# Seven-product quads: running sums copied inside PSUM, another product order, weight sums made by VectorE

### What is the reference?

```python
def rmsnorm(x, w):
    xf = x.astype(jnp.float32)
    y = xf * lax.rsqrt(jnp.mean(xf * xf, axis=-1, keepdims=True) + EPS)
    return (y * w.astype(jnp.float32)).astype(x.dtype)

def swiglu(x, w_gate, w_up, w_down):
    return (jax.nn.silu(x @ w_gate) * (x @ w_up)) @ w_down
...
        u = rmsnorm(h, ffn1_pre_norm[i])
        h = h + 0.5 * rmsnorm(swiglu(u, ffn1_w_gate[i], ffn1_w_up[i], ffn1_w_down[i]), ffn1_post_norm[i])
        ... (attention and mLSTM mixer)
        u = rmsnorm(h, ffn2_pre_norm[i])
        h = h + 0.5 * rmsnorm(swiglu(u, ffn2_w_gate[i], ffn2_w_up[i], ffn2_w_down[i]), ffn2_post_norm[i])
```

### What does the change do?

The weight sums go from GpSimd to VectorE. The order of the seven products becomes: the first on slot 0, two on slot 2 (T1, T2), one on slot 1, two on slot 3 (T3, and v), the last on slot 1 (T4). ScalarE makes four copies of 128x256 in a quad: three from one PSUM bank to another, on which later products then accumulate, and one to `scratch`. VectorE takes finished banks out with the scaling (gate) or the multiplication by the gate (up) in the same operation for the left half of the tokens; for the right half it adds the copy in `scratch`, and one operation per quad (`close_dve`) scales or multiplies.

```diff
-        FREED = (1, 5, 6, 7)
+        FREED = (1, 7, 3, 6)
+        ORDER = (0, 2, 3, 1)
...
-            product(0, 0, P, *v(0, 0), 0, 0, True)
-            weights(1)
-            product(1, 0, 2 * P, *v(1, 0), 1, 0, True)
+            product(0, 0, P, *v(0, 0), 0, True)
             weights(2)
             own.wait(pe, "t_lo", T1 + 1)
-            product(2, 0, P, *T(T1), 2, 1, True)
+            product(2, 0, P, *T(T1), 2, True)
+            own.wait(pe, "t_lo", T2 + 1)
+            copied(1)
+            product(2, 4 * P, P, *T(T2), 0, False)
+            weights(1)
+            product(1, 0, 2 * P, *v(1, 0), 1, False)
             weights(3)
-            own.wait(pe, "t_lo", T2 + 1)
-            own.wait(pe, "rcopy", 6 * i + (3 * q + 1 - 6 * LEADS))
-            product(3, 0, P, *T(T2), 0, 0, False)
+            own.wait(pe, "t_lo", T3 + 1)
+            copied(3)
+            product(3, 0, P, *T(T3), 0, False)
+            product(3, 4 * P, P, *v(1, 1), 3, False)
             own.wait(pe, "t_lo", T4 + 1)
-            product(1, P, 2 * P, *T(T4), 2, 0, False)
-            own.wait(pe, "t_lo", T3 + 1)
-            own.wait(pe, "rcopy", 6 * i + (3 * q + 2 - 6 * LEADS))
-            product(2, 4 * P, P, *T(T3), 0, 0, False)
-            product(3, 4 * P, P, *v(1, 1), 3, 0, True)
+            copied(4)
+            product(1, P, 2 * P, *T(T4), 2, False)
...
+        def sum_dve(dve, qd, e):
...
+                nc.vector.tensor_tensor(S1, A21, A22, ALU.add).then_inc(own["s_dve"], 1)
+                nc.vector.tensor_tensor(S3, A11, A21, ALU.subtract).then_inc(own["s_dve"], 1)
+                own.wait(dve, "s_dve", 4 * qd + 1)
+                nc.vector.tensor_tensor(S2, S1, A11, ALU.subtract).then_inc(own["s_dve"], 1)
+            else:
+                own.wait(dve, "s_dve", 4 * qd + 3)
+                nc.vector.tensor_tensor(S4, A12, S2, ALU.subtract).then_inc(own["s_dve"], 1)
+
+        def left_dve(dve, qd, m):
+            q, p = qd % 2, LEADS + qd // 2
+            psum = B[4 - 4 * q + (1, 2)[m]][:, t0]
+            own.wait(dve, "mm", 7 * qd + (4, 7)[m])
+            if q == 0:
+                nc.vector.tensor_tensor(scratch[:, m, t0], psum, r_b[:, t0], ALU.mult).then_inc(own["post"], 1)
+            else:
+                own.wait(dve, "silu_done", p + 1)
+                nc.vector.tensor_tensor(prod[:, 2 * p + m, t0], psum, scratch[:, m, t0], ALU.mult).then_inc(own["post"], 1)
+
+        def right_dve(dve, qd, m):
+            q = qd % 2
+            psum = B[4 - 4 * q + (3, 0)[m]][:, t0]
+            own.wait(dve, "mm", 7 * qd + (6, 5)[m])
+            own.wait(dve, "rcopy", 4 * qd + 4)
+            nc.vector.tensor_tensor(scratch[:, 2 * q + m, t1], psum, r5(q), ALU.add).then_inc(own["post"], 1)
+
+        def close_dve(dve, qd):
+            q, p = qd % 2, LEADS + qd // 2
+            own.wait(dve, "post", POST0 + 4 * qd + 4)
+            X = scratch[:, 2 * q:2 * q + 2, t1]
+            if q == 0:
+                nc.vector.tensor_tensor(X, X, r_b[:, None, t1].broadcast_to([P, 2, 256]), ALU.mult).then_inc(own["gate_scaled"], 1)
             else:
...
+                nc.vector.tensor_tensor(prod[:, 2 * p:2 * p + 2, t1], X, scratch[:, 0:2, t1], ALU.mult).then_inc(own["prod_ready"], 1)
...
             for qd in range(QUADS):
-                posts_dve(dve, qd, 0)
                 group_lo(dve, qd + 1, 0)
-                posts_dve(dve, qd, 1)
-                group_lo(dve, qd + 1, 1)
-                posts_dve(dve, qd, 2)
+                sum_dve(dve, qd + 1, 0)
+                sum_dve(dve, qd + 1, 1)
                 group_lo(dve, qd + 1, 2)
+                left_dve(dve, qd, 0)
+                right_dve(dve, qd, 1)
+                right_dve(dve, qd, 0)
                 if qd == QUADS - 1:
                     plo_dve(dve, 0)
-                posts_dve(dve, qd, 3)
                 group_lo(dve, qd + 1, 3)
-                if qd % 2 == 0:
-                    gate_scale_dve(dve, LEADS + qd // 2)
-                else:
-                    prod_dve(dve, LEADS + qd // 2)
+                left_dve(dve, qd, 1)
+                close_dve(dve, qd)
+                group_lo(dve, qd + 1, 1)
...
-        def r_copy_act(act, qd, e):
-
-            if qd >= 2 and e == 0:
-                own.wait(act, "prod_ready", LEADS + qd // 2)
-            own.wait(act, "mm", 7 * qd + (1, 4, 6)[e])
...
+        def copy_act(act, qd, e):
+
+            b = 4 - 4 * (qd % 2)
+            own.wait(act, "mm", 7 * qd + (1, 2, 3, 5)[e])
+            src = B[b + 2 if e == 1 else b][:, t0]
+            dst = (B[b + 1][:, t0], r5(qd % 2), B[b + 3][:, t0], B[b + 2][:, t0])[e]
+            nc.scalar.activation(dst, src, ACT.Copy).then_inc(own["rcopy"], 1)
...
             for qd in range(QUADS):
-                r_copy_act(act, qd, 0)
+                copy_act(act, qd, 0)
                 group_hi(act, qd + 1, 0)
                 if qd % 2 == 1:
                     silu_act(act, LEADS + qd // 2)
-                r_copy_act(act, qd, 1)
-                group_hi(act, qd + 1, 1)
-                r_copy_act(act, qd, 2)
+                copy_act(act, qd, 1)
+                copy_act(act, qd, 2)
                 group_hi(act, qd + 1, 2)
                 if qd == QUADS - 1:
                     phi_act(act, 0)
+                copy_act(act, qd, 3)
                 group_hi(act, qd + 1, 3)
+                group_hi(act, qd + 1, 1)
...
-            for qd in range(QUADS):
-                A11, A12, A21, A22 = raw_blocks(qd % 2)
-                S1, S3, S2, S4 = (wsum[:, a, :, :] for a in range(4))
...
```

More of the change, by code:

```diff
@@ L683, in block_build @@
         PAIRS = NI - LEADS
-        PER = {"mm": 14 * PAIRS, "post": 8 * PAIRS, "rcopy": 6 * PAIRS, "s_sum": 8 * PAIRS, "s_hi": 8 * PAIRS,
+        PER = {"mm": 14 * PAIRS, "post": 8 * PAIRS, "rcopy": 8 * PAIRS, "s_dve": 8 * PAIRS, "s_hi": 8 * PAIRS,
                "s_lo": 8 * PAIRS, "lead_out": 4 * LEADS, "gate_scaled": NI, "silu_done": NI, "prod_ready": NI, "phi": KF,
@@ L727, in pair_tiles @@
         def pair_tiles(p):
-            return lead_tiles(p) if p < LEADS else scratch[:, :, :]
+            return lead_tiles(p) if p < LEADS else scratch
         def split_slot(tile, k):
@@ L756, in sp_prog @@
                         qd = 2 * (i - LEADS - 1) + j // 2
-                        own.wait(sp, "s_sum", 4 * qd + 4)
-                        own.wait(sp, "s_lo", 4 * qd + 2)
+                        own.wait(sp, "s_dve", 4 * qd + 4)
+                        own.wait(sp, "s_lo", 4 * qd + 4)
                     sp_load(sp, i, j)
@@ L772, in block_pe, with product @@
             b = 4 - 4 * q
-            def product(g, off, step, a_hi, a_lo, bank, half, start):
+            def product(g, off, step, a_hi, a_lo, bank, start):
                 s = (N + g) % RING
@@ L778, in product @@
                     whi, wlo = w_hi[:, s, c:c + P], w_lo[:, s, c:c + P]
-                    o = B[b + bank][:, 256 * half:256 * half + 256]
+                    o = B[b + bank][:, 0:256]
                     nc.tensor.matmul(o, whi, a_hi(kk), start=(start and kk == 0), stop=False, skip_group_check=True)
@@ L785, in weights, with copied @@
             def weights(g):
-                own.wait(pe, "s_lo", 8 * i + (4 * q + g + 1 - 8 * LEADS))
+                own.wait(pe, "s_lo", 8 * i + (4 * q + ORDER.index(g) + 1 - 8 * LEADS))
+            def copied(c):
+                own.wait(pe, "rcopy", 8 * i + (4 * q + c - 8 * LEADS))
             def v(half, t):
@@ L861, in gate_scale_dve @@
         def gate_scale_dve(dve, p):
-            if p < LEADS:
-                own.wait(dve, "lead_out", 4 * p + 2)
-            else:
-                own.wait(dve, "post", POST0 + 4 * (2 * (p - LEADS) + 1))
-            G = pair_tiles(p)[:, 0:2, :]
+            own.wait(dve, "lead_out", 4 * p + 2)
+            G = lead_tiles(p)[:, 0:2, :]
             nc.vector.tensor_tensor(G, G, r_b[:, None, :].broadcast_to([P, 2, S]), ALU.mult).then_inc(own["gate_scaled"], 1)
         def prod_dve(dve, p):
[L872 to L875, removed]
+            own.wait(dve, "lead_out", 4 * p + 4)
             own.wait(dve, "silu_done", p + 1)
-            X = pair_tiles(p)
+            X = lead_tiles(p)
             nc.vector.tensor_tensor(prod[:, 2 * p:2 * p + 2, :], X[:, 0:2, :], X[:, 2:4, :], ALU.mult).then_inc(own["prod_ready"], 1)
@@ L891, in group_ap @@
             return wsum[:, 2 * g - 4:2 * g - 2, :, :].rearrange("p a k c -> p (a k c)"), slice(0, CH)
+        S1, S2, S3, S4 = (wsum[:, a, :, :] for a in range(4))
         def group_hi(act, qd, g):
             if qd == QUADS:
-                hi_upto(act, DN + g)
+                if g == 0:
+                    hi_upto(act, DN)
                 return
@@ L900, in group_hi @@
             else:
-                own.wait(act, "s_sum", 4 * qd + 2 * g - 2)
+                own.wait(act, "s_dve", 4 * qd + g + 1)
             if qd == 0:
@@ L912, in group_lo @@
             if qd == QUADS:
```

(58 more changed lines are left out.)

### Where does the old version spend its time?

The page is one execution under the profiler, slowest core; times in us unless marked ns, Lnnn a source line. Parts: engine busy times, 40 slices in busy tenths (PEclk is TensorE's granted clock), DMA queues, the critical chain, the costliest instruction groups (busy, mean ns, idle before and its releaser), DMA issues.

```text
span 1246.6 us, 17852 instructions
## 1 busy us (share of the span) xinstructions
PE 1190.0 (95%) x6860; PEld 1023.1 (82%) x6860; DVE 854.9 (69%) x1165; ACT 572.5 (46%) x885; POOL 397.4 (32%) x255
## 2 busy tenths in 40 slices
PE   9999899899999999999999999999998998999998
PEld 8889898888888886657887888788988988888887
DVE  6988878873334797765567873798888787333584
ACT  6544444443234636566343632654443444232473
POOL 6457657600002300000112102447657562000245
PEclk9999999989998999999999999999999999999998
DMA  6322323232332232111522233323323224223211
GB/s 212 102 74 95 101 70 99 101 102 102 101 92 54 66 108 64 45 41 35 153 85 69 85 102 101 101 70 100 101 70 98 84 85 135 91 95 101 101 35 68
DMA packets 101855, 112.00 MB, mean 90 GB/s; under 512 B 15294, under 2 KB 91678, under 8 KB 101542
## 3 DMA queue, kind: packets, MB, share of 16 engines
q1 hardware_dynamic: 97542, 109.18, 28.2%
q10 hardware_dynamic: 4256, 2.12, 0.6%
HBM read 108.12 MB, written 3.16 MB: 89 GB/s over the span
## 4 chain that ended last, share of the span: by engine, by line
PE 69%; DVE 14%; issue 8%; ACT 7%; DMA 1%; SPq 0%; POOL 0%; DVEq 0%; ACTq 0%
PE bank L303 14%; PE bank L305 13%; PE bank L304 13%; PE bank L780 4%; PE bank L782 4%; PE bank L781 4%; DVE w_lo L920 3%; DVE scratch L868 3%; DVE prod L878 3%; ACT w_hi L908 3%; PE bank L626 2%; PE bank L620 2%; PE bank L621 2%; ACT scratch L883 1%; PE bank L310 1%
## 5 line engine op out<-in xcount | busy, mean ns | idle before, releaser
L337 DVE TENSOR_TENSOR w_lo<-w_raw,w_hi 128x1024 fp32r<-128x1024 f32 x121 | 156.2, 1297 | 180.8 <-ACT w_hi L330 180.4
L330 ACT ACTIVATE w_hi<-w_raw 128x1024 fp32r<-128x1024 f32 x121 | 126.2, 1054 | 197.4 <-PE bank L305 191.5
L780 PE MATMUL bank<-T_hi,w_hi 128*128 128x256 f32 x576 | 170.2, 295 | 42.2 <-ACT scratch L1043 42.2
L781 PE MATMUL bank<-T_lo,w_hi 128*128 128x256 f32 x576 | 166.0, 288 | 0.0
L782 PE MATMUL bank<-T_hi,w_lo 128*128 128x256 f32 x576 | 165.9, 288 | 0.0
L780 PEld LDWEIGHTS bank<-T_hi,w_hi 128*128 128x128 f32 x576 | 113.6, 197 | 48.8 <-ACT scratch L1043 48.7
L303 PE MATMUL bank<-T_hi,w_hi 128*128 128x512 f32 x352 | 138.0, 392 | 4.2 <-DVE w_lo L337 4.2
L304 PE MATMUL bank<-T_lo,w_hi 128*128 128x512 f32 x352 | 137.6, 391 | 0.0
L305 PE MATMUL bank<-T_hi,w_lo 128*128 128x512 f32 x352 | 137.5, 391 | 0.0
L303 PE MATMUL bank<-v_hi,w_hi 128*128 128x512 f32 x328 | 132.8, 405 | 0.0
L305 PE MATMUL bank<-v_hi,w_lo 128*128 128x512 f32 x328 | 128.2, 391 | 0.0
(11 more groups left out here) (312 smaller groups left out, 2703.8 us busy)
## 6 DMA issues: line engine op xcount, KB each, us to landing
w_raw<-in_ffn_w_up SPq DMA_DIRECT2D x44, 512.0 KB, 3.9
w_raw<-in_ffn_w_down SPq DMA_DIRECT2D x44, 512.0 KB, 3.5
w_raw<-in_ffn_w_gate SPq DMA_DIRECT2D x43, 512.0 KB, 4.2
w_raw<-in_w_in SPq DMA_DIRECT2D x32, 512.0 KB, 3.6
w_raw<-in_w_out SPq DMA_DIRECT2D x8, 512.0 KB, 3.4
w_raw<-in_ple_w_gate SPq DMA_DIRECT2D x8, 512.0 KB, 3.3
x_tm<-in_x SPq DMA_DIRECT2D x4, 512.0 KB, 8.1
Mb<-m_rows ACTq DMA_DIRECT2D x8, 256.0 KB, 5.1
```

The costliest lines, as they stand in the source:

```text
L330: nc.scalar.activation(w_hi[:, s, :], w_raw[:, s, :], ACT.Copy).then_inc(w_hi_done, 1)
L337: nc.vector.tensor_tensor(w_lo[:, s, :], w_raw[:, s, :], w_hi[:, s, :].bitcast(F32), ALU.subtract).then_inc(w_lo_done, 1)
L780: nc.tensor.matmul(o, whi, a_hi(kk), start=(start and kk == 0), stop=False, skip_group_check=True)
L781: nc.tensor.matmul(o, whi, a_lo(kk), start=False, stop=False, skip_group_check=True)
```

### How long did it take before?

| | |
|---|---|
| median of 3 runs | 1253.93 us |
| profiled execution: its own time, its span | 1248.43 us, 1246.6 us |
| mean granted TensorE clock | 0.986 |
| busy: PE, DVE, ACT, POOL | 1190.0, 854.9, 572.5, 397.4 us |
| instructions of DVE, ACT, POOL | 1165, 885, 255 |
| stretch 160 to 200 us (inside the first layer's quads), busy of 40 us: PE, DVE, ACT, POOL | 36.90, 34.35, 18.58, 24.07 us |
| stretch 320 to 360 us (down projection): PE busy, granted clock | 40.00 us, 1.00 |
| chain that ended last, share: PE, DVE, ACT | 69%, 14%, 7% |
| on that chain: `scratch` scaled (L868), `prod` (L878), `w_lo` of the quads (L920), `w_hi` of the quads (L908) | 3% each |

### What was predicted before the run?

TensorE was taken to set the pace in the quads but for one wait. Waits 42 us, clock some 5 us, less 2 us at the lead's end: 1253.9 - 42 - 4, about 1208 us, range 1192 to 1232.

### Faster or slower?

Faster: a run takes 5.2% less time than it did.

The changed kernel takes 1185.13 us (median of 4 runs, 1183.95 to 1186.22) against 1250.15 us for the kernel before (4 runs, 1244.2 to 1255.1): a ratio of 0.948, 95% interval 0.943 to 0.953. That is 65 us less, where 46 us were forecast. The forecast started from 1253.9 us, the median of three runs; a fourth run of the kernel before makes it 1250.15.

The account below looks back on a forecast made before the run.

Parts of the forecast that it names:

- What TensorE waited for: In the quads TensorE sets the pace except for one wait, for ScalarE's first copy: 32 times, 42.2 us.
- Why that wait went: Once a pair the first copy overwrites `scratch`, still read by VectorE's gate-up product; copying to PSUM removes that cause.
- VectorE's load: With four sums added, VectorE needs 9.7 us a quad and barely fits below TensorE's 10.1 us.
- The feared end: VectorE exceeds the quad, copies run late, TensorE stalls 2 us every quad: 72 us lost, 1280 us; slower: 0.06.
- The term of the waits: TensorE's waits for the first copy in the quads go: 42.2 us saved.
- The term of the clock: Granted clock fell to 0.75 around such a gap; if those dips go too, some 5 us more.
- The end of the plain blocks: Doubled work at the lead's end, before the quads, may cost 2 us.

### Why the prediction came out right in its direction and too small

The main cause of the measured 65 us is that GpSimd's weight sums no longer run beside VectorE. With the sums moved to VectorE and nothing else changed, the kernel went from 1251.0 to 1195.3 us (56 us less); with them put back on GpSimd in the changed kernel it went from 1185.1 to 1226.9 us. Beside GpSimd a 1024-column difference or product with both inputs in SBUF took 2.3 us; alone, 1.22. Two of these stood ahead of the copy on which TensorE waited, and 2 x 1.1 us was nearly the whole stop of 2.3 us. The second cause is a tile: the old first copy overwrote the one that the product of gate and up still read.

- **What TensorE waited for (right).** The prediction put the loss on one wait, 32 times and 42.2 us, for ScalarE's first copy. It is gone from where it stood; 1.2 us are left in two new waits.
- **Why that wait went (half right).** The prediction gave it to the scratch tile: the first copy now goes to PSUM and need not wait for the product of gate and up. Doubling that tile in the kernel before, alone, gave 44 us (1251.0 to 1206.7), so the link is real. But the prediction treated the move of the sums as a cost that VectorE had to bear, and it was the larger gain. Each edit alone removes most of the same stop, so 44 and 56 do not add: together, in the old order, they gave 61 us (1189.2 against 1250.5). On top of the doubled tile the move of the sums still gave 17.5 us; on top of the moved sums the tile gave 6. The product order and the copies inside PSUM added 0 to 4 us. With the tile alone VectorE was busy 38.9 of 40 us; with the sums alone 16 stops of up to 0.3 us were left.
- **VectorE's load (right, on the safe side).** Forecast 9.7 us a quad against 10.1; measured 34.90 us in 40, or 8.8 us in 10.08. The rows' lengths were added, but successive operations overlap: four sums of 0.69 us started 0.61, 0.60 and 0.72 us apart. The feared end, a stall in each quad at 1280 us, did not come; with the sums on GpSimd the same order did stall 32 times, up to 1.4 us, for the second slot's weights.
- **The term of the waits (failed in size).** It was put at 42 us, read from the idle time between matmuls. A modelled matmul end covers 0.16 us of each of the 32 stops, and the next start comes 0.10 us late, so the distances between starts give 50.4 us.
- **The term of the clock (failed in size, and in proportion the most).** It was put at some 5 us, judged from one dip. In the quads the lowered clock cost 7.4 us, and up to 3.7 us more went outside them, about 11 in all; the mean clock rose from 0.986 to 0.996. That such dips come from the stops was shown by putting stops back into the changed kernel (18 of them, 45.9 us): the clock fell to 0.975 and the time rose by 70 us, half as much again as the stops themselves.
- **The end of the plain blocks (right in size).** 2 us were charged there. Two new waits of TensorE, in the first quad of each layer, cost 1.7 us; ScalarE's first copy came late.
- **The start of the down projections (left out of the sum).** Two waits of TensorE of 2.1 us there, 4.5 us by starts, went as well. They stayed in every kernel with the old order of the products and were gone in every one with the new order.

So 42 + 5 - 2, which is 45 and was taken as 46, became about 50 + 11 + 4.5 - 2. Of the 23 us between 1208 and 1185, 19 are these terms; the other 4 are the starting point, 1253.9 us over three runs and 1250.2 over four. The time lay 7 us under the lower end of the range.

The Trainium skill, "SBUF — State Buffer", section "Who interferes with whom", says that a VectorE instruction with two SBUF inputs contends with a GpSimd instruction that reads SBUF, and that one with at most one SBUF input outside the two-port modes does not. The traces agree with both halves: 2.3 against 1.22 us for two inputs in SBUF, and 0.41 us beside a GpSimd sum, as without one, for a 128x256 operation with one input from PSUM.

The Trainium skill, "TensorE: Matmul & The Clock Gate", section "What's actually happening", says that the throttled clock is the default and activity releases it, at half rate or full. The traces agree in direction: after one stop of the kernel before, the granted clock was 0.50 and matmuls started every 0.21 us, then every 0.12 us again.

### What carries over to other kernels?

Ask of a wait not only who released it but how long the releaser's operations take and whether they take the same elsewhere: one line with two durations (1.23 and 2.30 us) points to contention, and moving the other engine's work onto the slowed one can unload it. Here VectorE took on 144 operations and, with nothing else changed, its busy time fell from 854.9 to 843.2 us. Price a stop of TensorE with the clock that follows it, and read its length from the distance between starts, not from the idle time between matmuls.

When two edits each remove most of a gain, they share a chain; run each alone before crediting either.

### What did the runs show of the hardware?

- The granted clock falls after stops of TensorE of about 2.3 us, but not after each. In the kernel before it fell after 5 of 15: the stops near 154 and 202 us kept 1.00 and the one near 178 fell (0.62 over 177 to 181 us). With stops of 2.4 to 3.9 us put back into the changed kernel it fell after 15 of 18. With GpSimd's sums put back into the changed kernel, 32 stops of at most 1.4 us left the mean clock at 0.995 to 0.997.
- The fall is to half the clock (1.2 of 2.4 GHz), and the matmuls slow by less than a factor of two: the spacing of 128x256 matmuls went from 0.12 to 0.21 us. The kernel before over 3 us behind one of its stops (busy time by engine, then the granted clock, 0.50), and its timeline there:

```profile
178.20:181.20 3.00, 2.83 (x13) 2.83 (x14) 1.13 (x2) 0.64 (x2) 2.44 (x2) 0.50 0.01 3
```

```profile
178.37 0.58 PE L780 MATMUL bank<-T_hi,w_hi 128*128 128x256 f32 x1 [2.31 <-ACT scratch L1043]
178.75 0.41 PE L781 MATMUL bank<-T_lo,w_hi 128*128 128x256 f32 x1
178.97 0.41 PE L782 MATMUL bank<-T_hi,w_lo 128*128 128x256 f32 x1
179.18 0.41 PE L780 MATMUL bank<-T_hi,w_hi 128*128 128x256 f32 x1
```

- A ScalarE copy of 128x256 from one PSUM bank to another took 368 ns against 379 for one to SBUF, and TensorE's accumulation on the copied values cost nothing that shows: TensorE was busy 40.00 of 40 us in a stretch of quads (count, then length in ns: least, median, most):

```profile
L1075 ACT ACTIVATE bank<-bank x108: 365/368/386, 59.3 to 984.9; 128x256 f32<-128x256 f32 x108
L1075 ACT ACTIVATE scratch<-bank x36: 375/379/383, 60.2 to 981.3; 128x256 f32<-128x256 f32 x36
```
